# Layer norms of a two-block transformer kernel: one norming instruction per half on VectorE and ScalarE, scale and bias applied to the turned features

## The edit

The norm goes into a class. Rows are normed without gain and bias by one instruction per half, half 0 on VectorE and half 1 on ScalarE; gain and bias, loaded once as columns, are applied per chunk of 128 features as the turned rows are copied to hT, four chunks on each of the two engines. x gets its gain and bias on GpSimd in a later stage (first norm, and third of layer 0), or is turned back from hT in the router stage (second norm). The third norm moves into the expert stage: `NormedFeatures` in layer 0, and in layer 1 `NormedRows`, where three of four halves are finished on TensorE through a diagonal of the row factors. In the stages with a projection the first row tile is turned ahead of the last weight tile of the second, and the last half of alpha times x is added on TensorE. The logits of both tiles are computed in the norm's stage.

```diff
+class LayerNorm:
+    BY_DVE = (4, 5, 6, 7)
+    def __init__(self, k, x, source, hT, which, c, eps=1e-5):
+        self.k, self.x, self.source, self.hT, self.which, self.eps = k, x, source, hT, which, eps
+        self.st = k.sb("ln_stats", [P, NT, 2, 6], ctx=c)
+        self.mv = k.sb("ln_mean_var", [P, NT, 2], ctx=c)
+        self.rs = k.sb("ln_rstd", [P, NT, 1], ctx=c)
+        self.shift = k.sb("ln_shift", [P, NT, 1], ctx=c)
+    def half(self, tt, j):
+        return self.x[:, tt, j * 512:(j + 1) * 512]
+    def stats(self, tt, j):
+        k = self.k
+        k.nc.vector.bn_stats(self.st[:, tt, j, :], self.source(tt, j)).then_inc(k.half_summed.up(), 1)
+    def variance(self, dve, tt):
+        k, v = self.k, self.k.nc.vector
+        dve.wait_ge(k.half_summed.sem, k.half_summed.count)
+        k.v(v.bn_aggr(self.mv[:, tt, :], self.st[:, tt, :, :].rearrange("p a b -> p (a b)")))
+        v.tensor_scalar(self.rs[:, tt, :], self.mv[:, tt, 1:2], self.eps, None, ALU.add).then_inc(k.shift_ready.up(), 1)
+    def root(self, act, tt):
+        k = self.k
+        act.wait_ge(k.shift_ready.sem, k.shift_ready.at(tt + 1))
+        k.nc.scalar.activation(self.rs[:, tt, :], self.rs[:, tt, :], ACT.Sqrt).then_inc(k.norms_rooted.up(), 1)
+    def inverse(self, dve, tt):
+        k = self.k
+        dve.wait_ge(k.norms_rooted.sem, k.norms_rooted.at(tt + 1))
+        k.v(k.nc.vector.reciprocal(self.rs[:, tt, :], self.rs[:, tt, :]))
+    def factors(self, dve, tt):
+        k = self.k
+        self.inverse(dve, tt)
+        k.nc.vector.scalar_tensor_tensor(out=self.shift[:, tt, :], in0=self.mv[:, tt, 0:1], scalar=-1.0,
+                                         in1=self.rs[:, tt, :], op0=ALU.mult,
+                                         op1=ALU.mult).then_inc(k.row_factors.up(), 1)
+    def normed_dve(self, tt):
+        k = self.k
+        k.nc.vector.tensor_scalar(self.half(tt, 0), self.source(tt, 0), self.mv[:, tt, 0:1], self.rs[:, tt, :],
+                                  ALU.subtract, ALU.mult).then_inc(k.rows_normed.up(), 1)
+    def normed_act(self, act, tt):
+        k = self.k
+        act.wait_ge(k.row_factors.sem, k.row_factors.at(tt + 1))
+        k.nc.scalar.activation(self.half(tt, 1), self.source(tt, 1), ACT.Identity, bias=self.shift[:, tt, :],
+                               scale=self.rs[:, tt, :]).then_inc(k.normed_by_act.up(), 1)
+    def turned(self, pe, tt):
+        k = self.k
+        for j, done in enumerate((k.rows_normed, k.normed_by_act)):
+            pe.wait_ge(done.sem, done.at(tt + 1))
+            for n in range(4):
+                ch = 4 * j + n
+                last = k.nc.tensor.transpose(k.ps[:, 4 + 2 * tt + j, n * P:(n + 1) * P],
+                                             self.x[:, tt, ch * P:(ch + 1) * P], k.ident)
+            last.then_inc(k.rows_turned.up(), 1)
+    def feature(self, eng, tt, ch):
+        k, (n, layer) = self.k, self.which
+        eng.wait_ge(k.rows_turned.sem, k.rows_turned.at(2 * tt + ch // 4 + 1))
+        src = k.ps[:, 4 + 2 * tt + ch // 4, ch % 4 * P:(ch % 4 + 1) * P]
+        dst = self.hT[:, ch, tt * P:(tt + 1) * P]
+        gain, bias = (k.norm_cols[:, i:i + 1] for i in (((2 * (n - 1) + m) * 2 + layer) * DC + ch for m in range(2)))
+        if eng is k.nc.scalar:
+            eng.activation(dst, src, ACT.Identity, bias=bias, scale=gain).then_inc(k.act_evacuated.up(), 1)
+        else:
+            eng.tensor_scalar(dst, src, gain, bias, ALU.mult, ALU.add).then_inc(k.dve_evacuated.up(), 1)
+    def features_dve(self, dve, tt):
+        for ch in self.BY_DVE:
+            self.feature(dve, tt, ch)
+    def features_act(self, act, tt):
+        for ch in range(DC):
+            if ch not in self.BY_DVE:
+                self.feature(act, tt, ch)
...
+def gain_rows(k, x, gb):
+    pool, k_pool = k.nc.gpsimd, k.rows_gained
+    for tt in range(NT):
+        for j in range(2):
+            half = x[:, tt, j * 512:(j + 1) * 512]
+            pool.tensor_tensor(half, half, gb[:, 0, j * 512:(j + 1) * 512], ALU.mult).then_inc(k_pool.up(), 1)
+            pool.wait_ge(k_pool.sem, k_pool.count)
+            pool.tensor_tensor(half, half, gb[:, 1, j * 512:(j + 1) * 512], ALU.add).then_inc(k_pool.up(), 1)
+            pool.wait_ge(k_pool.sem, k_pool.count)
+def norm_and_turn(k, x, loads, products, hT, which, logits=None):
...
-                keep_busy(k, 7, 6 if products else 14)
-                if products:
-                    for n in range(4):
-                        projected(n, (0, 1)).then_inc(k.products.up(), 1)
-                    for tt in range(NT):
-                        for n in range(4, 8):
-                            last = projected(n, (tt,))
-                        last.then_inc(k.products.up(), 1)
-                if hT is not None:
-                    turned(0)
-                    if logits:
-                        keep_busy(k, 7, 3)
-                        pe.wait_ge(k.act_evacuated.sem, k.act_evacuated.at(2))
-                        logits(hT, 0)
-                        keep_busy(k, 7, 2)
-                    else:
-                        keep_busy(k, 7, 12 if products else 8)
-                    turned(1)
-                    keep_busy(k, 3, 3 if logits else 5)
...
+                keep_busy(k, 7, 2)
+                nc.tensor.matmul(k.ps[:, 3, :], k.alpha_ident, half_of(1, 1), start=True, stop=False,
+                                 skip_group_check=True)
+                for n in range(4):
+                    projected(n, (0, 1)).then_inc(k.products.up(), 1)
+                for n in range(4, 8):
+                    last = projected(n, (0,))
+                last.then_inc(k.products.up(), 1)
+                for n in range(4, 8):
+                    if n == 7:
+                        norm.turned(pe, 0)
+                    last = projected(n, (1,))
+                last.then_inc(k.products.up(), 1)
+                if logits:
+                    pe.wait_ge(k.small_loaded.sem, k.small_loaded.at(16 * len(loads)))
+                    logits(hT, 0, lambda ch: norm.wait_feature(pe, 0, ch))
+                    keep_busy(k, 7, 4)
+                else:
+                    keep_busy(k, 7, 14)
+                norm.turned(pe, 1)
+                if logits:
+                    logits(hT, 1, lambda ch: norm.wait_feature(pe, 1, ch))
+                else:
+                    keep_busy(k, 3, 5)
...
                 for tt in range(NT):
-                    act.wait_ge(k.shift_ready.sem, k.shift_ready.at(tt + 1))
-                    nc.scalar.activation(rs[:, tt, :], rs[:, tt, :], ACT.Sqrt).then_inc(k.norms_rooted.up(), 1)
-                    if hT is not None:
-                        copied(nc.scalar, tt, 0)
-                        if tt == 0:
-                            copied(nc.scalar, tt, 1)
+                    norm.root(act, tt)
+                    norm.normed_act(act, tt)
+                    norm.features_act(act, tt)
+                act.wait_ge(k.small_loaded.sem, k.small_loaded.at(16 * len(loads)))
...
+                    norm.stats(tt, j)
...
-                    for j in range(1 if products else 0, 2):
-                        summed(tt, j)
-                    dve.wait_ge(k.half_summed.sem, k.half_summed.at(3 + tt if products else 2 * (tt + 1)))
-                    k.v(v.bn_aggr(mv[:, tt, :], st[:, tt, :, :].rearrange("p a b -> p (a b)")))
-                    v.tensor_scalar(rs[:, tt, :], mv[:, tt, 1:2], eps, None, ALU.add).then_inc(k.shift_ready.up(), 1)
-                    if tt == 0:
-                        dve.wait_ge(k.small_loaded.sem, k.small_loaded.at(16 * len(loads)))
-                    rows = x[:, tt, :] if products else k.ps[:, 2 * tt:2 * tt + 2, :].rearrange("p a n -> p (a n)")
-                    k.v(v.scalar_tensor_tensor(out=x[:, tt, :], in0=rows, scalar=mv[:, tt, 0:1], in1=gb[:, 0, :],
-                                               op0=ALU.subtract, op1=ALU.mult))
-                    dve.wait_ge(k.norms_rooted.sem, k.norms_rooted.at(tt + 1))
-                    k.v(v.reciprocal(rs[:, tt, :], rs[:, tt, :]))
-                    for j in range(2):
-                        v.scalar_tensor_tensor(out=half_of(tt, j), in0=half_of(tt, j), scalar=rs[:, tt, :],
-                                               in1=gb[:, 1, j * 512:(j + 1) * 512], op0=ALU.mult,
-                                               op1=ALU.add).then_inc(k.rows_normed.up(), 1)
-                if hT is not None:
-                    copied(nc.vector, 1, 1)
+                    summed(tt, 1)
+                    norm.variance(dve, tt)
+                    norm.factors(dve, tt)
+                    norm.normed_dve(tt)
+                    norm.features_dve(dve, tt)
...
+            sp.dma_start(k.norm_cols[:, :], k.dram["norm_columns"]).then_inc(k.small_loaded.up(16), 16)
...
-            mla_heads(k, hT, t0, ones, trig, swap[:, :], mask, q_T, k_T, v)
```

(207 more changed lines are left out.)

72 lines of the change are left out of this document (26 added, 46 removed).

## The computation

```python
def layer_norm(x, g, b, eps=LN_EPS):
    return _standardize(x, eps) * g + b      # (x - mean) * rsqrt(var + eps), over 1024 features

for layer in range(DEPTH_2):                 # 2
    mix = mixer_ab(h, ...) if layer % 2 == 0 else mla(h, ...)
    h = layer_norm(DN_ALPHA * h + mix, ln1_g[layer], ln1_b[layer])
    xa = mem_cross_attention(h, mem, xa_wq[layer], xa_wkv[layer], xa_wo[layer])
    h = layer_norm(DN_ALPHA * h + xa, ln2_g[layer], ln2_b[layer])
    ff = hier_moe(h, ...)                    # routed: 32 experts, 2 per row
    h = layer_norm(DN_ALPHA * h + ff, ln3_g[layer], ln3_b[layer])
```

## Where the time went without the edit

| | |
|---|---|
| time, median of 3 (range) | 2334.2 us (2333.72 to 2335.74) |
| the profiled execution: time, span | 2334.07 us, 2332.0 us |
| PE, DVE, ACT, POOL busy, share of the span | 88%, 43%, 27%, 17% |
| statistics of a half (L789) | 24 of 681 to 700 ns |
| scaling and bias of a half (L814) | 24 of 744 to 753 ns |
| granted TensorE clock, mean | 0.948 |

### One profiled run, no edit

One profiled execution on the slowest core, in us unless ns is written; L12 is line 12 of the kernel. 1 busy time (PEld: TensorE's weight loads), 2 busy tenths in 40 slices (PEclk: granted clock), 3 DMA queues, 4 the chain that ended last, 5 costly groups with the idle time before them and its releaser, 6 DMA issues. The chain is left out here.

```text
span 2332.0 us, 34643 instructions
## 1 busy us (share of the span) xinstructions
PE 2042.1 (88%) x13880; PEld 1215.7 (52%) x13880; DVE 1001.5 (43%) x2320; ACT 622.0 (27%) x1566; POOL 404.6 (17%) x402
## 2 busy tenths in 40 slices
PE   8999777677777768998989999989999999999897
PEld 7865323233333213887765545444678755555443
DVE  5448866665565643358551111111475721111112
ACT  5344443343343432324320000000263310000000
POOL 2024544433333430020000000000020000000000
PEclk9999888888978968999999999999999999999999
DMA  8168999999999997314569999999635689999996
GB/s 301 35 223 329 418 418 417 417 418 417 415 417 419 418 420 290 136 40 150 180 256 414 428 426 426 428 427 426 249 116 207 226 329 427 426 427 427 427 426 267
DMA packets 130341, 784.91 MB, mean 337 GB/s; under 512 B 14320, under 2 KB 25200, under 8 KB 63088
## 3 DMA queue, kind: packets, MB, share of 16 engines
q1 hardware_dynamic: 89408, 503.45, 53.6%
q0 software_dynamic: 36864, 268.45, 27.9%
q10 hardware_dynamic: 3904, 10.72, 1.2%
HBM read 777.34 MB, written 5.24 MB: 336 GB/s over the span
## 5 line engine op out<-in xcount | busy, mean ns | idle before, releaser
L501 PE MATMUL banks<-weight_ring,window_rows_T 128*64 128x256 f32 x2688 | 307.2, 383 | 33.2 <-DMA weight_ring<-in_moe_w_up 21.8
L3493 DVE COPY expert_hidden_T<-banks 128x256 f32<-128x256 f32 x64 | 27.2, 425 | 666.6 <-PE banks L3236 666.6
L1640 PE MATMUL banks<-weights_then_pairs,row_gates 64*64 64x512 f32 x1352 | 207.9, 708 | 113.0 <-ACT row_gates L1631 112.7
L501 PEld LDWEIGHTS banks<-weight_ring,window_rows_T 128*64 128x64 f32 x2688 | 200.3, 138 | 150.4 <-issue 40.1
L1615 DVE SCALAR_TENSOR_TENSOR weights_then_pairs<-weights_then_pairs,h_rows 128x1024 f32<-128x1024 f32 x169 | 206.7, 1223 | 162.0 <-DMA weights_then_pairs<-in_peer_rows,row_index 155.8
L1605 POOL DMA_INDIRECT weights_then_pairs<-in_peer_rows,row_index x169 | 190.2, 1126 | 260.4 <-PE banks L1640 237.8
L3459 ACT ACTIVATE expert_outputs<-banks 128x512 f32<-128x512 f32 x64 | 38.2, 597 | 611.2 <-PE banks L501 611.2
L3392 POOL COPY window_rows_T<-sorted_rows_T 128x512 f32 x62 | 38.1, 614 | 824.3 <-PE banks L501 755.6
L1640 PEld LDWEIGHTS banks<-weights_then_pairs,row_gates 64*64 64x64 f32 x1352 | 45.9, 147 | 249.0 <-issue 248.6
L1640 PE MATMUL banks<-row_pairs,row_gates 64*64 64x512 f32 x696 | 109.9, 720 | 64.6 <-ACT row_gates L1631 64.6
L1623 ACT ACTIVATE row_dots_squashed<-row_dots 128x1 f32<-128x1 f32 x256 | 51.8, 202 | 371.5 <-DVE weights_then_pairs L1615 248.0
(11 more groups left out here) (489 smaller groups left out, 3287.6 us busy)
## 6 DMA issues: line engine op xcount, KB each, us to landing
weight_ring<-in_moe_w_gate SPq DMA_DIRECT2D x44, 2048.0 KB, 28.7
weight_ring<-in_moe_w_up SPq DMA_DIRECT2D x42, 2048.0 KB, 33.1
weight_ring<-in_moe_w_down SPq DMA_DIRECT2D x24, 2048.0 KB, 33.6
more_weight_slots<-in_moe_w_up SPq DMA_DIRECT2D x20, 2048.0 KB, 30.4
more_weight_slots<-in_moe_w_down SPq DMA_DIRECT2D x20, 2048.0 KB, 29.3
gain_bias_h_T<-in_moe_w_gate SPq DMA_DIRECT2D x20, 2048.0 KB, 30.8
sixth_weight_slot<-in_moe_w_down SPq DMA_DIRECT2D x20, 2048.0 KB, 31.0
weight_ring<-in_xa_wkv SPq DMA_DIRECT2D x8, 2048.0 KB, 28.7
```

The lines of the kernel that those rows point to most:

```text
L501: return k.nc.tensor.matmul(out, lhsT, rhs, start=start, stop=stop)
L1640: last = k.nc.tensor.matmul(k.ps[places, 2 * tt + half, :], self.gate[tokens, b, :], self.pairs[j % PAIR_BUFFERS][tokens, D + half * 512:D ...
L3493: nc.vector.tensor_copy(b.hid_T[:, e % 2, :, :].rearrange("p m n -> p (m n)"), k.ps[:, TURN_BANK, 0:2 * P]).then_inc(k.turned_copied.up(), 1)
```

## Forecast, written ahead of the run

The norms were taken to bound the kernel where the change acts, VectorE working with hardly a gap. Savings of 6.3 us, less about 0.4 for GpSimd's passes, gave 2328.3 us, 8 times in 10 between 2325.8 and 2331.5.

## Timing with the edit

The edit hardly moved the run time (+0.3%).

| | before | after |
|---|---|---|
| time, median (range) | 2334.2 us (2332.1 to 2337.02, 9 runs) | 2340.17 us (2337.3 to 2343.57, 9 runs) |
| ratio to before, 95% interval | | 1.003 (1.0022 to 1.0039) |
| profiled execution: time, span | 2334.07, 2332.0 us | 2339.69, 2338.0 us |

The kernel became 6 us slower; 5.9 us less had been forecast (2334.2 to 2328.3). The two profiled spans differ by 6.0 us too, so the traces can be laid side by side. For each stage the table has how much later the same event comes after the change, and what the stage between added.

The account below looks back on a forecast made before the run.

Parts of the forecast that it names:

- the term for this: GpSimd's new passes beside VectorE: about 0.4 us taken from the 6.3 us of savings.
- its one way to end slower: GpSimd's 24 new passes, 15 us at 0.6 each, half on the chain, router losing 1 us per layer: 2338 us; slower 0.06.
- time saved ahead of an expert stage passes through: Expert stages: weight transfers take the DMA engines whole, but slots are full before each begins, so earlier savings should pass through.
- The last norm: Last norm's chain, 9.0 us: new VectorE order about 8 us, starting about 1 us earlier; 2 us saved.
- The third norm of layer 0: Takes 10.5 us; starts a microsecond earlier, one pass per engine, feature copies end about 2.7 us earlier.
- The first norms: Save less, as the first tile's transposes (about 1 us) stand ahead of the last products: 0.6 us each, 1.2 together.
- The second norms: First norms' saving plus logits wait of about 2 us, mostly lost to router copies: 0.2 us each gained.
- The router stage: Logits wait of about 2 us goes; four more ScalarE copies, about 2.4 us, precede its casts, table load and exponentials.
- 6.3 had been counted: Savings of all norms and routers taken together, 6.3 us, before about 0.4 off for GpSimd's passes.

## Looking back

### Why the prediction was wrong

The forecast was 2328.3 us (2325.8 to 2331.5), faster with a chance of 0.67; 2340.17 us was measured, 6 us slower than before, outside the range and on the other side.

**The main cause: GpSimd and VectorE hold each other up.** The change gives the rows of x their gain and bias later, by eight GpSimd passes of 128x512 beside the query projection of each cross attention. The step of the forecast that failed is the term for this: 0.4 us in all, with 0.6 us as the length of a pass (all 24 are 14.4 us so, a little less than the 15 it names). The passes took 1.27 to 2.17 us, and VectorE's low parts of weights and inputs, which TensorE waits for in just this stage, went from 1.22 to 2.32 us and from 0.69 to 1.78 us. Each of the two stages grew by 3.75 us, from 26.0 to 29.8, 7.5 together. With eight such passes put into the kernel before, and nothing else, it took 2341.58 us against 2334.69; with the passes left out of the changed kernel it took 2334.91 us; with all of them kept, but started only after VectorE's seventh of eight weight parts, 2335.24 us, and the stage was 26.04 us long, as before the change. The prediction named this as its one way to end slower, with 2338 us, and gave slower a chance of 0.06. It erred in the size: it counted the passes as work beside an engine and did not ask what VectorE does in those stages. Before the change VectorE works there from 1768.90 to 1778.55 without a gap over 0.3 us, and TensorE has no wait for its low parts; after it TensorE's matmuls waited 2.7 us for them and its weight loads 3.5 us.

The Trainium skill, page "SBUF — State Buffer", section "SBUF: two separate sides", says that GpSimd and VectorE share one pair of ports, held for a whole instruction, and that a VectorE instruction with two SBUF inputs needs it against a GpSimd one that reads SBUF. The traces agree: both VectorE instructions above have two SBUF inputs and became 1.1 us longer, with passes of 1.29 us when alone; and in the kernel with the passes later, two copies of the query, with one input and that from PSUM, ran beside such passes (1781.90 and 1782.24) and took 0.43 and 0.42 us, where before the change they took 0.42 and 0.41.

The third place with such passes, beside the attention heads at the start of layer 1 (MLA), shows the other side: there VectorE mostly waits, two of its multiplications took 1.42 and 0.72 us instead of 0.43, and the stretch behind them did not move (1.92 us later than before the change at the start of the stage, 1.93 later at 1682.79).

**A second cause that the sum left out: the weight transfers became slower.** The forecast said that time saved ahead of an expert stage passes through, and took the stages themselves as unchanged. They grew by 1.13 and 2.18 us in the trace. The rate of their transfers fell from 426-427 to 424-425 GB/s. The 384 bytes per partition for the norm columns move the tiles allocated behind them; with this space alone set aside in the kernel before, the rate is 424-425 too, and it took 2338.01 us against 2334.69. With the columns at the other end of SBUF and the passes later the rate was 427 and the kernel took 2331.1 us against 2334.46. That the place of the tiles sets the rate is shown; by what mechanism is open. How much of the time this is, is known less well. The expert stage of layer 0 took 438.4 to 439.6 us in the three traces with the higher rate and 440.7, in one 442.9, with the lower. That of layer 1 took 440.5 to 440.8 with the lower and 438.5 and 438.6 with the higher, but 440.6 in the trace with the columns at the other end.

The Trainium skill, page "DMA: Bandwidth & Descriptors", section "How a descriptor splits into AXI transactions", says that for a descriptor which does not start at a multiple of 256 bytes, bytes ahead of its start are fetched and not used, and still cost beats. 384 is no such multiple. But what the shift moves here is where the transfers write, and no run tells whether the start is the reason.

**The norms themselves, part by part.**
- The last norm, 2 us forecast: 1.93 us. The sum came out, its parts by luck: 1 us had been counted for the chain of about 8 us and 1 us for the earlier start. They gave 1.29 and 1.14, and 0.50 went again behind the last copy, which the forecast did not count.
- The third norm of layer 0, 2.7 us forecast: 2.48 us. Right, and it passed through to the MLA stage.
- The first norms, 0.6 us each: 0.26 and 0.20 us. The sign was right, the size not. Norming a half took ScalarE 0.8 us, where its plain copy of that size takes 0.6, and four feature copies took it 1.50 us; that these make the difference is not shown.
- The second norms, 0.2 us each gained: 0.10 and 0.28 us lost. The router stage had been reckoned about 0.4 us longer (2 us of waiting gone, 2.4 us of copies added) and got 0.34 and 0.17 us shorter, since the wait of 1.7 us for the logits went and VectorE waited 1.30 us for ScalarE instead. But the norm's stage, in which the logits of the second tile now stand, grew by 0.44 and 0.45 us; the forecast had let it shrink by the 0.6 us of a first norm.

Together the six norms and their routers gave 4.5 us where 6.3 had been counted (-0.26 - 0.20 + 0.44 + 0.45 - 0.34 - 0.17 - 2.48 - 1.93). Against them stand 7.5 us from the projection stages and 3.3 from the expert stages; with 0.3 us less ahead of the first norm this gives the 6.0 us of the traces. The 3.4 us that the kernel was faster with both causes of loss taken away agree in kind with the 4.5.

### What to carry to other kernels

Work moved to an idle GpSimd is not free when VectorE has instructions with two SBUF inputs at the same time: look up what VectorE does in that stage and who waits for it, and start the passes where it waits. Started there, the passes of this kernel no longer lengthened the stage (26.04 us against 29.8). Count a GpSimd pass by a row of its own kind; a plain copy of this size took 0.61 us, an operation with two inputs 1.29. Where the transfers take the DMA engines whole, a new tile in front of the buffers is a change too: compare the rate of a long stretch before and after. Here the rate came back with the small tile at the other end.

### What had not been expected of the hardware

- The two engines take turns, one instruction each. In the changed kernel their instructions end at 1772.94 (GpSimd), 1774.02 (VectorE), 1775.18, 1775.73, 1776.90 and 1777.97 us. Each loses a little less than the instruction of the other takes alone: VectorE 1.1 us to passes of 1.29, GpSimd 0.87 us (2.16 against 1.29) to a VectorE instruction of 1.22 and 0.34 us (1.63 against 1.29) to one of 0.69.
- Setting aside 384 bytes per partition, never touched, took about 2.5 GB/s of 427 from transfers of 2048 KB.
- Norming a half from PSUM costs VectorE 0.80 us and from SBUF 0.54 us; ScalarE takes 0.78 and 0.82 us, with a scale and a bias per row, where its plain copy takes 0.60.
